# A decoder step on eight cores: the copies of the key and value caches issued in 21 pieces over the first projection

## The diff under test

Each copy is divided into pieces of at most 128 rows (512 KB): 1 piece of the smallest cache, 4 of the middle one, 16 of the largest. The bytes are the same. In `copy_out`, before every sixth tile from the start of the second chunk (tile 17, 23, 29, ... 137 of 202), ScalarE waits until the tile before it is done and issues one piece. So the pieces are issued in order over 120 tiles, all by ScalarE and within the first projection. The final wait counts 21 transfers in place of 3.

```diff
--- before.py
+++ after.py
@@ -94,13 +94,13 @@
                         sp.sem_clear(sem)
 
 
-def project_in(nc, ph, x_high, x_low, chunks, kept, x_source=None, ident=None, pad_rows=(), few=None, beside=None):
-
-
-
-
-
-    NB = 6
+def project_in(nc, ph, x_high, x_low, chunks, kept, x_source=None, ident=None, pad_rows=(), few=None, beside=()):
+
+
+
+
+
+    NB, BESIDE = 6, 6
     CW = max(w.shape[1] for w, _ in chunks)
     RAW = 1 if x_source is not None else SLOTS
     work = [(c, tile) for c, (_, tiles) in enumerate(chunks) for tile in tiles]
@@ -207,7 +207,7 @@
             ks, cw = slice(j * KD // 2, (j + 1) * KD // 2), chunks[0][0].shape[1]
             return wc[:, 0, ks, 0:cw], w_high[:, 0, ks, 0:cw], w_low[:, 0, ks, 0:cw]
 
-        def copy_out(eng, copy, parity, out_sem, split, split_w, also=None):
+        def copy_out(eng, copy, parity, out_sem, split, split_w, also=()):
             if x_source is not None:
                 for t in range(SLOTS):
                     split(t)
@@ -215,6 +215,9 @@
             for n, (c, (lo, rows, dsts)) in enumerate(work):
                 if x_source is not None and c == 0 and n + SLOTS < n_first:
                     split(n + SLOTS)
+                if n >= ends[0] and (n - ends[0]) % BESIDE == 0 and (n - ends[0]) // BESIDE < len(also):
+                    eng.wait_ge(s["tile_done"], n)
+                    also[(n - ends[0]) // BESIDE](eng)
                 if n % 2 != parity:
                     continue
                 cw = width(n)
@@ -223,8 +226,6 @@
                 if before[n]:
                     eng.wait_ge(s[f"stored{n % NB}"], before[n])
                 copy(stage[0:rows, n % NB, 0:cw], ps[n % NB][0:rows, 0:cw]).then_inc(out_sem, 1)
-                if also is not None and n == ends[0] + 1 - (ends[0] + 1 + parity) % 2:
-                    also(eng)
 
         @block.vector
         def _(dve):
@@ -2182,11 +2183,15 @@
         odd_out = {n: sem(f"oo_{n}") for n in ("stored0", "stored1", "w_in_loaded")}
         window_out = {n: sem(f"wa_{n}") for n in ("stored0", "stored1")}
 
-        def shift_caches(eng):
+        def shift_caches():
 
             for w, cache in zip(WINDOWS, caches):
-                eng.dma_start(o[f"kv{w}_sample"][0:w - DT].rearrange("r k n -> r (k n)"),
-                              cache[DT:].rearrange("r k n -> r (k n)")).then_inc(kv_stored, 16)
+                n = -(-(w - DT) // P)
+                for lo in range(0, w - DT, -(-(w - DT) // n)):
+                    hi = min(w - DT, lo + -(-(w - DT) // n))
+                    yield lambda eng, w=w, cache=cache, lo=lo, hi=hi: eng.dma_start(
+                        o[f"kv{w}_sample"][lo:hi].rearrange("r k n -> r (k n)"),
+                        cache[DT + lo:DT + hi].rearrange("r k n -> r (k n)")).then_inc(kv_stored, 16)
 
         def new_keys(eng):
 
@@ -2199,14 +2204,15 @@
                     if g == 0:
                         eng.dma_start(o[f"kv{w}"][n:, kv], p1[SAMPLE_ROW - n:SAMPLE_ROW, cols]).then_inc(kv_stored, 16)
 
-        KV_STORES = NG + 4 * NG + 2
+        shifts = list(shift_caches())
+        KV_STORES = len(shifts) + 4 * NG + 2
         with nc.sbuf_tensor("x_high", [P, KD, ALL_ROWS], FP32R) as x_high, nc.sbuf_tensor("x_low", [P, KD, ALL_ROWS], FP32R) as x_low:
             pad_rows = [(p_pad[0:PAD, 0:SHIFT_W], a["const_zeros"][0:PAD, :]), (p_pad[0:PAD, SHIFT_W:], a["const_zeros"][0:PAD, 0:TAPS_W]),
                         (ps_pad[0:PAD, TAPS0 + AW:], a["const_ones"]), (ps_pad[0:PAD, TAPS0:TAPS0 + AW], a["state_conv"]),
                         (p_sp[0:1, 0:SHIFT_W], a["state_shift"]), (p_s[NS:, 0:SHIFT_W], a["const_zeros"][NS:, :]),
                         (p_sp[NS:, 0:SHIFT_W], a["const_zeros"][NS:, :])]
             project_in(nc, "ei", x_high, x_low, chunks(a["w_rec"], CW_REC, rec_tiles) + chunks(a["w_gate"], CW_GATE, gate_tiles), even_in,
-                       x_source=a["xT"], ident=ident, pad_rows=pad_rows, beside=shift_caches)
+                       x_source=a["xT"], ident=ident, pad_rows=pad_rows, beside=shifts)
         time_mix(nc, ident, p_pad, p_s, p_sp, a["const_rwkv"], a["state_rwkv"], [a[n] for n in PARAMS], ya, yas,
                  o["rwkv"], o["rwkv_sample"], o["shift"], o["shift_sample"], mix_out)
         with nc.sbuf_tensor("x1_high", [P, KD, X_ROWS], FP32R) as x1_high, nc.sbuf_tensor("x1_low", [P, KD, X_ROWS], FP32R) as x1_low, \
```

## The program it belongs to

```python
DEC_SEQ = 8
C_GROUPS = ((128, 1), (512, 4), (2048, 16))          # window, dilation
# even layer: p = x @ w_in ; RWKV-7 mixing beside a short convolution, gates, w_out, layer norm
# odd layer:  p = x @ w_in ; windowed attention in three groups, gate, w_out, layer norm
def dilated_window_attn_sample(q, k, v, kv_buf, window, dilation):
    kcat = jnp.concatenate([kv_buf[:, :, 0].astype(k.dtype), k], axis=1)
    vcat = jnp.concatenate([kv_buf[:, :, 1].astype(v.dtype), v], axis=1)
    ...
    keep = min(window, Wb + T)
    new_buf = jnp.stack([kcat, vcat], axis=2)[:, Wb + T - keep:]
    return o, lse, new_buf
```

## Where the time went without the edit

| | before |
|---|---|
| median time of the runs | 2354.32 us |
| time of the profiled execution | 2353.84 us |
| span of its slowest core (core 4) | 2352.0 us |
| spans of the eight cores | 2319.8 to 2352.0 us |
| TensorE busy | 1860.0 us (79%) |
| VectorE, ScalarE, GpSimd busy | 837.0, 412.3, 889.0 us |
| the three cache copies issued, from the span's start | 105.1 to 106.4 us |
| median time of their issuing instructions on ScalarE's queue | 0.617 us |
| TensorE busy in 600 to 780 us, where the phase ends | 155.01 us |

### Its profile

The page is one execution under the profiler, slowest core; times in us unless marked ns, Lnnn a source line. Parts: engine busy times, 40 slices in busy tenths (PEclk is TensorE's granted clock), DMA queues, the critical chain, the costliest instruction groups (busy, mean ns, idle before and its releaser), DMA issues. The chain is left out here.

```text
span 2352.0 us, 49478 instructions; the slowest of 8 cores (2319.8 to 2352.0 us)
## 1 busy us (share of the span) xinstructions
PE 1860.0 (79%) x22061; PEld 1579.0 (67%) x22061; DVE 837.0 (36%) x1463; ACT 412.3 (18%) x873; POOL 889.0 (38%) x487
## 2 busy tenths in 40 slices
PE   4959999999998378787878789078867999964354
PEld 4959999999998267676767678034436777753221
DVE  3200000000000367778887876235541000032224
ACT  2200000000000133333333233012211000032210
POOL 3101111111320555657575653446643556400102
PEclk8979999999999589898989899589988999987677
DMA  6692222111211412121212110464503333237511
GB/s 182 155 174 92 70 69 69 63 63 62 82 64 54 110 31 61 41 65 41 65 40 65 37 41 13 128 239 161 153 21 135 113 109 116 76 123 181 169 68 73
DMA packets 112795, 215.98 MB, mean 92 GB/s; under 512 B 14508, under 2 KB 64356, under 8 KB 112408
## 3 DMA queue, kind: packets, MB, share of 16 engines
q1 hardware_dynamic: 102224, 160.35, 23.7%
q0 software_dynamic: 10112, 41.53, 5.4%
q10 hardware_dynamic: 248, 10.94, 2.5%
HBM read 161.94 MB, written 69.26 MB: 98 GB/s over the span
## 5 line engine op out<-in xcount | busy, mean ns | idle before, releaser
L196 PE MATMUL ei_ps<-ei_w_high,x_high 128*128 128x336 f32 (+4 forms) x1616 | 495.9, 307 | 55.1 <-DVE ei_stage L225 23.8
L196 PE MATMUL ei_ps<-ei_w_high,x_low 128*128 128x336 f32 (+4 forms) x1616 | 495.9, 307 | 0.0
L196 PE MATMUL ei_ps<-ei_w_low,x_high 128*128 128x336 f32 (+4 forms) x1616 | 495.6, 307 | 0.0
L196 PEld LDWEIGHTS ei_ps<-ei_w_high,x_high 128*128 128x128 f32 (+2 forms) x1616 | 298.4, 185 | 58.0 <-issue 35.6
L196 PEld LDWEIGHTS ei_ps<-ei_w_low,x_high 128*128 128x128 f32 (+2 forms) x1616 | 298.7, 185 | 1.8
L196 PEld LDWEIGHTS ei_ps<-ei_w_high,x_low 128*128 128x128 f32 (+2 forms) x1616 | 297.8, 184 | 1.8
L225 DVE COPY ei_stage<-ei_ps 128x336 f32<-128x336 f32 (+4 forms) x101 | 48.4, 479 | 614.2 <-PE ei_ps L196 559.2
L161 POOL TENSOR_TENSOR ei_w_high<-ei_w,ei_one 128x2688 fp32r<-128x2688 f32 (+1 forms) x13 | 54.2, 4167 | 539.1 <-PE ei_ps L196 529.6
L1164 PE MATMUL eo_b<-eo_w,eo_yT 128*128 128x512 f32 (+1 forms) x352 | 165.5, 631 | 8.8 <-ACT eo_yT L1279 8.8
L225 ACT COPY ei_stage<-ei_ps 128x336 f32<-128x336 f32 (+4 forms) x101 | 42.2, 418 | 623.4 <-PE ei_ps L196 571.9
L196 PE MATMUL oi_ps<-oi_w_high,x_high 128*128 128x512 f32 (+1 forms) x352 | 141.9, 403 | 6.1 <-POOL oi_w_low L164 6.1
(11 more groups left out here) (269 smaller groups left out, 3249.9 us busy)
## 6 DMA issues: line engine op xcount, KB each, us to landing
oi_w<-in_odd_w_in POOLq DMA_DIRECT2D x10, 2048.0 KB, 9.0
s_p<-ei_stage SPq DMA_DIRECT2D x120, 168.0 KB
eo_taps<-s_p SPq DMA_DIRECT2D x30, 512.0 KB, 7.3
em_cur<-s_p SPq DMA_DIRECT2D x32, 384.0 KB, 5.3
em_prv<-s_p SPq DMA_DIRECT2D x32, 384.0 KB, 7.1
ei_w<-in_w_rec POOLq DMA_DIRECT2D x8, 1344.0 KB, 8.8
s_p<-oi_stage SPq DMA_DIRECT2D x42, 256.0 KB, 2.0
out_kv_sample<-in_cache ACTq DMA_DIRECT2D x1, 8160.0 KB
```

What stands on the lines that cost most here:

```text
L196: mm = nc.tensor.matmul(ps[n % NB][0:rows, 0:cw], x[:, k, lo:lo + rows], y[:, b, k, 0:cw], start=(k == 0 and i == 0), stop=(k == KD - 1 an ...
```

## On the chip

New time over old: 0.9916, so faster.

The first four runs of the changed kernel gave times from 2332.86 to 2421.06 us. The ratio to the kernel before is 0.9916, with a 95% interval from 0.9888 to 0.9945: 0.6% to 1.1% faster. The profiled execution took 2332.86 us, its slowest core (core 6) 2331.1 us.

The account below looks back on a forecast made before the run. It took TensorE to bound the kernel in the first projection, stopped once during the cache copies. Taking off 26 us and putting back 2 gave 2354 - 24 = 2330 us, with 2318 to 2342 us in 8 cases of 10.

Parts of the forecast that it names:

- The size of the stop: First projection, 120 to 180 us: TensorE issued 218 matmuls where 392 fit, 174 missing, 26.6 us; 26 us taken off.
- The 2 us put back for leftover contention: First projection: 2 us added back to the time, against the 26 us taken off, for contention left after the change.
- Every core gains, and nothing later hides it: Whole kernel: every core had the stop, and the next phase begins when the projection ends, so the gain stays.
- The slack of the buffers: First projection's tile stores: six buffers cover six tiles, 22 us; a store takes some 30 us or more during the copies.
- The turn of the packets: DMA engines during the copies: a store's 8 rows per engine each wait behind one 44 KB packet of about 3.8 us.
- The rival forecast: First projection: each piece holds TensorE up for 2.8 us, 59 us paid for 26 won, 2387 us; slower by over 2%: 0.03.
- The added issues on ScalarE: First projection: 18 issues added on ScalarE, which is mostly idle; no time was put on for them.

## Looking back

### Why the prediction was right, and which of its steps were off

**The main cause.** Three cache copies of 10.9 MB, issued together at 105 us, held back the stores of the projection's tiles until the copies were through: from 140 to 150 us 23 packets of the stores passed, where TensorE makes work for some 345. The buffers for tiles filled, then the PSUM banks, and TensorE stopped for 23.8 us on the slowest core (19.4 to 25.6 us on the eight). Divided into 21 pieces and spaced, the copies leave no such stop. Behind its first chunk, where the copies are issued, the first projection went from 654.5 to 626.8 us (mean of the cores), 27.6 us less; as a whole it went from 731.5 to 706.1 us, and the slowest core from 2352.0 to 2331.1 us. With the pieces all issued together again that part took 652.0 us, and with no copies at all 626.8 us on the four cores that can be compared. The forecast was 2330 us, and the runs took 2332.86 and 2333.34 us. That they came so near is in part luck: the same kernel took 2325.45 to 2339.89 us on another occasion.

**The size of the stop: right.** Counting the matmuls missing from 120 to 180 us on core 4 gave 26.6 us. On that core the part behind the first chunk fell from 653.6 to 626.8 us, by 26.8 us; over the eight cores it was 24.5 to 30.1 us. Counting missing work was better than the row of waits (23.8 us), as it holds the slow restart too: from 150 to 180 us the granted clock was 0.54 before and 1.00 after. By 180 to 240 us both kernels ran 392 matmuls at full clock, so the stop left nothing behind.

**The 2 us put back for leftover contention: this term was not there.** Behind the first chunk the changed kernel and the kernel without copies take the same 626.8 us on every core compared, and so does the kernel with a piece at every tile. Forecast were 24 us of gain; in the projection it was 27.6 us where the change acts, and some us of scatter elsewhere hid part of it in the first set.

**Every core gains, and nothing later hides it: the first part held, the second is open within a few us.** The mean of the cores' spans fell by 20.6 us and the slowest by 20.9, against 25.4 in the whole projection. Behind the projection the changed kernel took 5 us longer in one profile and 7 in the other, and other kernels without a stop took 1 to 3 us longer. On cores 0 to 3 alone the two profiles of the changed kernel differ by 20 us there, so this was not resolved.

**The slack of the buffers: this step was wrong.** The slack is how long the stores can be late before TensorE has to wait. The forecast said that six buffers cover 22 us. A tile can wait in two places, six buffers and six PSUM banks, so the slack is 12 tiles, 12 x 3.7 = 44 us. The trace before says so: the copies were issued at 105.1 us, TensorE worked on until 149.4 us, 44 us later, and VectorE waited 48.5 us for a store where TensorE waited only 23.8 us. Copies from 105 us to about 172 us are 67 us, less 44 leaves 23. With the pieces issued in two piles, of about 35 and 28 us (the first from 96 to about 131 us), VectorE and ScalarE waited up to 16.5 us for stores and TensorE did not stop (703.6 us of projection, ratio 0.989, 0.9861 to 0.9918). By a slack of 22 us it would have stopped at both. The error did not touch the sum, which took the stop from the missing matmuls.

**The turn of the packets: right in kind, too small in size.** The forecast had each of a store's packets wait behind one of 44 KB and 3.8 us, some 30 us for a store. Here are the queues of core 4 in the middle of the stop of the stores before, 140 to 150 us (packets, MB, share of 16 engines; q10 holds the copies, q1 the stores, q0 a weight load of GpSimd):

```profile
q10 hardware_dynamic: 24, 1.57, 89.5%
q0 software_dynamic: 19, 0.10, 9.5%
q1 hardware_dynamic: 23, 0.03, 0.8%
```

The queues move nearly equal numbers of packets. The Trainium skill, on the page "DMA: Bandwidth & Descriptors", section "Queues, rings and completion order", says that an engine goes round its queues packet by packet; the trace agrees in that the packets of the copies and of the stores are equal in number, 24 and 23 in 10 us. A packet of a copy has 1.57 MB / 24 = 65 KB and takes 0.895 x 160 / 24 = 6.0 us. Each engine gets 1.5 store packets through in 10 us, so by estimate the 8 rows of a store that fall to it take 53 us. The mean of 44 KB and 3.8 us was too low mostly because 60 packets of 4 bytes were counted in it; over the 188 others it is 58 KB and 5.0 us. With the pieces all issued together, the same stretch:

```profile
q10 hardware_dynamic: 80, 1.31, 64.0%
q0 software_dynamic: 81, 0.44, 29.0%
q1 hardware_dynamic: 80, 0.09, 2.4%
```

The numbers are equal again, and the stores get over three times as many packets through: half of the copies' 80 packets are of 4 bytes, and the other half, of 32 KB, take about 0.640 x 160 / 40 = 2.6 us. But TensorE makes a tile of 128 rows every 3.7 us, which is 345 rows in 10 us. 80 are too few, the stores still pile up, and the projection is only 2.5 us shorter behind its first chunk. So a packet of half the size helps, and not enough. With a piece at every tile there are moments without a copy in between, and from 120 to 130 us:

```profile
q10 hardware_dynamic: 109, 1.84, 96.1%
q1 hardware_dynamic: 518, 0.61, 18.7%
```

Here 518 store packets pass, more than the 345 needed. In the six stretches of 10 us from 110 to 170 us they are 202 to 518, 359 on the mean; the buffers cover the poorer ones, neither VectorE nor ScalarE waits for a store, and TensorE does not stop.

**The rival forecast, a loss of 59 us if each piece held TensorE up for its 2.8 us: it had no share.** After the change TensorE is busy in every us from 90 to 240 us on core 4, and even a piece at every tile, with the DMA engines at 0.97, cost no matmul.

**The added issues on ScalarE, taken as free: right.** The 21 instructions have a median of 0.517 us each, spread over 440 us. No wait of TensorE for a tile that ScalarE had to copy out shows up in the trace after.

### What to carry to other kernels

A large copy that nobody waits for is not free: issued in one go it can hold back small stores that somebody does wait for. Work out for how long the stores can be late (all the places where a tile can wait, times the time of a tile) and keep each burst of copies below that; here, with a slack of 44 us, 5.6 MB at a time (35 us) was fine and 10.9 MB (67 us) was not, and finer spacing won nothing more. Look for waits on the landing of small transfers just behind the issue of a large one, and price the stop by the work missing from the stretch.

### What the runs showed of the hardware that was not expected

- The busy share of the DMA engines does not tell whether transfers stand in the way: at 0.87 to 0.91 TensorE stopped, at 0.93 to 0.97 it ran without a gap. What differed was how many store packets got through in 10 us, 17 to 25 in the stretches from 120 to 170 us against 202 to 518.
- The same 10.9 MB took 2.5% of 16 engines in whole transfers and 1.7% in pieces of 512 KB with gaps between them; all pieces together took 2.4% again on the same core. It is the crowding, not the division, that made the packets slow.
- Issuing can hold the issuing engine: three whole copies took ScalarE 1.94 us, 21 pieces together 16.11 us, and six copies in runs of 2 KB 44.87 us, long enough to stop TensorE for 19.7 us by itself.
